# The expert stage fetches its token rows through an on-chip table instead of from a scattered copy

### What is the reference?

```python
D_MODEL, SEQ, N_EXPERTS, D_EXPERT, TOP_K = 1024, 1024, 32, 512, 2

def hierarchical_moe(x, wr_g, br_g, wr_e, br_e, w_gate, w_up, w_down):
    T, D = x.shape
    xf = x.astype(jnp.float32)
    pg = jax.nn.softmax(xf @ wr_g.astype(jnp.float32) + br_g.astype(jnp.float32), axis=-1)
    grp = jnp.argmax(pg, axis=-1)
    pg_sel = jnp.take_along_axis(pg, grp[:, None], axis=-1)
    le = (xf @ wr_e.astype(jnp.float32) + br_e.astype(jnp.float32)).reshape(T, N_GROUPS, EXPERTS_PER_GROUP)
    le = jnp.take_along_axis(le, grp[:, None, None], axis=1)[:, 0]
    top_p, top_i = lax.top_k(jax.nn.softmax(le, axis=-1), TOP_K)
    wts = pg_sel * top_p / jnp.sum(top_p, axis=-1, keepdims=True)
    eid = grp[:, None] * EXPERTS_PER_GROUP + top_i
    flat_e = eid.reshape(-1)
    flat_t = jnp.repeat(jnp.arange(T, dtype=jnp.int32), TOP_K)
    flat_w = wts.reshape(-1)
    order = jnp.argsort(flat_e)
    se, st, sw = flat_e[order], flat_t[order], flat_w[order]
    counts = jnp.bincount(flat_e, length=N_EXPERTS)
    starts = jnp.cumsum(counts) - counts
    pcounts = (counts + MOE_BLOCK - 1) // MOE_BLOCK * MOE_BLOCK
    pends = jnp.cumsum(pcounts)
    pstarts = pends - pcounts
    slot = pstarts[se] + jnp.arange(T * TOP_K) - starts[se]
    n_slots = -(-(T * TOP_K) // MOE_BLOCK) * MOE_BLOCK + N_EXPERTS * MOE_BLOCK
    slot_tok = jnp.full((n_slots,), T, jnp.int32).at[slot].set(st)
    slot_w = jnp.zeros((n_slots,), x.dtype).at[slot].set(sw.astype(x.dtype))
    nblk = n_slots // MOE_BLOCK
    blk_e = jnp.minimum(jnp.searchsorted(pends, jnp.arange(nblk) * MOE_BLOCK, side="right"), N_EXPERTS - 1)
    xpad = jnp.concatenate([x, jnp.zeros((1, D), x.dtype)], axis=0)
    xb = xpad[slot_tok].reshape(nblk, MOE_BLOCK, D)

    def expert_block(args):
        xe, e = args
        h = jax.nn.silu(xe @ w_gate[e]) * (xe @ w_up[e])
        return h @ w_down[e]

    yb = lax.map(expert_block, (xb, blk_e)).reshape(n_slots, D)
    out = jnp.zeros_like(xpad).at[slot_tok].add(yb * slot_w[:, None])
    return out[:T]

# in trunk_layer, last layer:
h2_l = (rms_norm(x, norm2_g) * (1 + sc2_l) + sh2_l).reshape(B * L, D)
y = hierarchical_moe(h2_l, *moe_args)
return x + g2_l * y.reshape(B, L, D), None
```

### What was edited?

The normalised rows are stored in token order to a plain `normed_rows`, at the start of the fifth block. VectorE, TensorE and ScalarE build `table` (128 x 58): entry [lane, block] is the token of row `block * 128 + lane`, by a product of one-hot lanes and one-hot blocks times the token number, and zero for rows that no token has. In the sixth block GpSimd, no longer ScalarE, fetches each step's 128 rows with an indirect DMA whose row numbers are a column of the table; in the loop it first copies the column. The zero fill of `expert_in` is gone. The order of the steps comes from a new formula, which gives the same alternation of single and paired steps, and the loop has at least one trip.

```diff
-        NX = 21 + NE + 2
-        x_rows = nc.dram_tensor("expert_in", (NX * P, D), F32).ap()
+        NX = 21 + NE + 5
+        xn_dram = nc.dram_tensor("normed_rows", (L, D), F32).ap()
...
-            for rows in (x_rows, y_dram):
-                sp.dma_start(rows.rearrange("(p b) (a n) -> p (b a) n", p=P, n=256),
-                             zrow.unsqueeze(1).broadcast_to([P, NX * D // 256, 256])).then_inc(s2_fill, 16)
+            sp.dma_start(y_dram.rearrange("(p b) (a n) -> p (b a) n", p=P, n=256),
+                         zrow.unsqueeze(1).broadcast_to([P, NX * D // 256, 256])).then_inc(s2_fill, 16)
...
         @b5.sync
+            for t in range(NT):
+                sp.dma_start(xn_dram[t * P:(t + 1) * P, :], xn[t]).then_inc(s5_xn, 16)
             sp.wait_ge(s5_ex, 1)
...
         @b5.gpsimd
-            for n, slot in enumerate((slot1, slot2)):
-                pool.wait_ge(s5_slot, n + 1)
-                for t in range(NT):
-                    e.indirect_dma_start(x_rows[:, :], bass.IndirectOffsetOnAxis(ap=slot[:, t:t + 1], axis=0),
-                                         xn[t], None).then_inc(s5_rows, 16)
...
         @b5.scalar
+            act.wait_ge(s5_tab, 1)
+            nc.scalar.activation(table, psum[:, 4, 0:NB], ACT.Copy).then_inc(s5_table, 1)
...
         @b5.vector
+            for n, sf in enumerate((slf1, slf2)):
+                at_slot = sf.unsqueeze(2)
+                chain(e.tensor_tensor(above[:, n], at_slot.broadcast_to([P, NT, NB + 1]),
+                                      blk_edge.unsqueeze(1).broadcast_to([P, NT, NB + 1]), ALU.is_ge))
+                e.tensor_tensor(blk_id[:, n], above[:, n, :, 0:NB], above[:, n, :, 1:NB + 1], ALU.subtract)
+                chain(e.tensor_reduce(blk_no[:, n], above[:, n], AX.X, ALU.add))
+                chain(e.tensor_scalar(blk_no[:, n], blk_no[:, n], -float(P), float(P), ALU.mult, ALU.add))
+                chain(e.tensor_tensor(lane[:, n], sf, blk_no[:, n], ALU.add))
+                chain(e.tensor_tensor(blk_id[:, n], blk_id[:, n], tok_col.broadcast_to([P, NT, NB]), ALU.mult))
+                e.tensor_tensor(row_hot[:, n], lane[:, n].unsqueeze(2).broadcast_to([P, NT, P]),
+                                lane_row.unsqueeze(1).broadcast_to([P, NT, P]), ALU.is_equal).then_inc(s5_lane, 1)
...
         @b5.tensor
+            for n in range(2):
+                pe.wait_ge(s5_lane, n + 1)
+                for t in range(NT):
+                    last = nc.tensor.matmul(psum[:, 4, 0:NB], row_hot[:, n, t], blk_id[:, n, t],
+                                            start=n + t == 0, stop=n * NT + t == 2 * NT - 1)
+            last.then_inc(s5_tab, 1)
...
         @b6.gpsimd
+            def rows_in(s):
+                b = rows_of(s)
+                if isinstance(b, int):
+                    which = table[:, b:b + 1]
+                else:
+                    which = loop_rows
+                    col = table[:, bass.ds(b, 1)]
+                    nc.gpsimd.tensor_tensor(loop_rows, col, loop_zero, ALU.add).then_inc(s6_col, 1)
+                    pool.wait_ge(s6_col, s - NS)
+                    nc.gpsimd.tensor_tensor(loop_mark[:, bass.ds(s - NS, 1)], epst, epst, ALU.add)
+                nc.gpsimd.indirect_dma_start(xg, None, xn_dram[:, :], bass.IndirectOffsetOnAxis(ap=which, axis=0)
+                                             ).then_inc(s6_xg, 16)
+
+            pool.wait_ge(s5_table, 1)
+            pool.wait_ge(s5_xn, 16 * NT)
+            rows_in(0)
+            for s in range(1, NS + 1):
+                pool.wait_ge(s6_X, s)
+                rows_in(s)
             n = trips(pool)
+            with pool.Fori(0, n) as i:
+                pool.wait_ge(s6_X, i + (NS + 1))
+                rows_in(i + (NS + 1))
...
         @b6.scalar
-            def rows_in(s):
-                act.dma_start(xg, row_block(x_rows, rows_of(s))).then_inc(s6_xg, 16)
...
             def step(s):
                 gate(s)
                 tokens(s + 1)
-                rows_in(s + 2)
                 if not isinstance(s, int) or s:
                     result(s - 1, None if isinstance(s, int) and s == 1 else (s - 1) * 16)
                 hidden(s)
 
-            act.wait_ge(s5_rows, 16 * 2 * NT)
-            rows_in(0)
             tokens(0)
-            rows_in(1)
```

More of the change, by code:

```diff
@@ L881, in _ @@
             sp.wait_ge(s2_zrow, 1)
-            for rows in (x_rows, y_dram):
-                sp.dma_start(rows.rearrange("(p b) (a n) -> p (b a) n", p=P, n=256),
-                             zrow.unsqueeze(1).broadcast_to([P, NX * D // 256, 256])).then_inc(s2_fill, 16)
+            sp.dma_start(y_dram.rearrange("(p b) (a n) -> p (b a) n", p=P, n=256),
+                         zrow.unsqueeze(1).broadcast_to([P, NX * D // 256, 256])).then_inc(s2_fill, 16)
             sp.wait_ge(s2_pw, 16)
-            sp.wait_ge(s2_fill, 32)
+            sp.wait_ge(s2_fill, 16)
         @b2.gpsimd
@@ L1998, in trunk @@
         NF = len(FULL_R)
[L1999 to L2004, removed]
+        singles = [("rank", r) for r in FULL_R]
+        pairs = [("rank", PAIR_R[i], PAIR_R[i + 1]) for i in range(0, len(PAIR_R), 2)]
+        NS = len(singles) + len(pairs)
+        STEPS6, done_pairs = [], 0
+        for i in range(NS):
+            if (i * len(pairs) + 20) // NS > done_pairs:
+                STEPS6.append(pairs[done_pairs])
+                done_pairs += 1
+            else:
+                STEPS6.append(singles[i - done_pairs])
+        WIDTH = [len(u) - 1 for u in STEPS6]
+        NF = len(FULL_R)
         FULL_ROW = len(PAIR_R) * 64
@@ L2008, in first_row @@
         def first_row(s):
-            r = STEPS6[s][0]
+            kind, r = STEPS6[s][0:2]
             return (r - 12) * 64 if r >= 12 else FULL_ROW + (r - 1) * P
@@ L2041, in trunk @@
         exs, loop_e, loop_n = at(203, NE, dt=I32), at(203.25, NE + 1, dt=I32), at(203.5, 1, dt=I32)
+        NB = NX
+        table, loop_rows, loop_mark = at(193, NB, dt=I32), at(193.5, 1, dt=I32), at(193.75, NE + 3)
+        loop_zero = at(193.53125, 1, dt=I32)
+        loop_y = at(193.5625, NE + 1, dt=I32)
+        row_hot, blk_id, above = at(32, 2, NT, P), at(57, 2, NT, NB), at(60.75, 2, NT, NB + 1)
+        blk_edge, lane_row, tok_col = at(184.25, NB + 1), at(181, P), at(185, NT, 1)
+        blk_no, lane = at(185.125, 2, NT), at(185.25, 2, NT)
         fifth = ExitStack()
@@ L2053, in trunk @@
         s5_gt, s5_rk, s5_hot, s5_exf = sems5("gt rk hot exf")
+        s5_xn, s5_lane, s5_tab, s5_table = sems5("xn lane tab table")
         FT = FE // P
@@ L2060, in trunk @@
         s6_G, s6_U, s6_D = sem("s6_G"), sem("s6_U"), sem("s6_D")
-        s6_xg = sem("s6_xg")
+        s6_xg, s6_col = sem("s6_xg"), sem("s6_col")
         gw = expert_w_gate.rearrange("a e (p k) f -> p (a e) (k f)", p=P)
@@ L2071, in trunk @@
                 if u >= 0:
-                    order6 += [(kind, u, h) for h in range(len(STEPS6[u]))]
+                    order6 += [(kind, u, h) for h in range(WIDTH[u])]
         place6 = {k: (i % NR, i // NR + 1, order6[i - NR] if i >= NR else None) for i, k in enumerate(order6)}
@@ L2080, in expert_in @@
             slot, n, before_ = place6[kind, s, h]
-            r = STEPS6[s][h]
+            r = STEPS6[s][1 + h]
             ex = sp.value_load(exs[0:1, r:r + 1], min_val=0, max_val=NE - 1)
@@ L2105, in _ @@
             e.memset(ones5, 1.0)
+            e.memset(loop_zero, 0)
             e.memset(gpad, NEG)
@@ L2113, in _ @@
             e.iota(rev_col, [[0, 1]], base=NE - 1, channel_multiplier=-1, **f)
+            e.iota(blk_edge, [[P, NB + 1]], base=0, channel_multiplier=0, **f)
+            e.iota(lane_row, [[1, P]], base=0, channel_multiplier=0, **f)
+            e.iota(tok_col, [[P, NT]], base=0, channel_multiplier=1, **f)
             e.iota(e_col, [[0, 1]], base=0, channel_multiplier=1, **f).then_inc(s5_iota, 1)
-            for n, slot in enumerate((slot1, slot2)):
-                pool.wait_ge(s5_slot, n + 1)
-                for t in range(NT):
-                    e.indirect_dma_start(x_rows[:, :], bass.IndirectOffsetOnAxis(ap=slot[:, t:t + 1], axis=0),
-                                         xn[t], None).then_inc(s5_rows, 16)
+            e.iota(loop_y, [[1, NE + 1]], base=LOOP_ROW // P - 1, channel_multiplier=0, **f).then_inc(s5_iota, 1)
+            pool.wait_ge(s5_iota, 2)
+            e.iota(loop_y[:, 0:1], [[0, 1]], base=first_row(NS - 1) // P, channel_multiplier=0, **f).then_inc(s5_iota, 1)
         @b5.scalar
@@ L2251, in _ @@
             e.tensor_copy(loop_e[0:1, 1:1 + NE], blkf[0:1])
-            r = STEPS6[NS - 1][0]
+            r = STEPS6[NS - 1][1]
             e.tensor_copy(loop_e[0:1, 0:1], exf[0:1, r:r + 1])
-            e.tensor_copy(loop_n[0:1], bend[0:1, NE - 1:NE]).then_inc(s5_loop, 1)
+            e.tensor_scalar(loop_n[0:1], bend[0:1, NE - 1:NE], 1.0, None, ALU.max).then_inc(s5_loop, 1)
         @b5.tensor
@@ L2322, in rows_of @@
         def rows_of(s):
```

(26 more changed lines are left out.)

### What did one profiled run look like?

One profiled execution on the slowest core, in us unless ns is written; L12 is line 12 of the kernel. 1 busy time (PEld: TensorE's weight loads), 2 busy tenths in 40 slices (PEclk: granted clock), 3 DMA queues, 4 the chain that ended last, 5 costly groups with the idle time before them and its releaser, 6 DMA issues. The chain is left out here.

```text
span 1824.3 us, 22095 instructions
## 1 busy us (share of the span) xinstructions
PE 1497.3 (82%) x8704; PEld 808.6 (44%) x8704; DVE 710.6 (39%) x1095; ACT 401.4 (22%) x783; POOL 405.6 (22%) x403
## 2 busy tenths in 40 slices
PE   3999999989998956249899970499999999999930
PEld 0644566474544433148884440244444333344410
DVE  2267495735556544545583234011111111011117
ACT  3201112134443433115221120111111111111114
POOL 0000002416657565315650003000000000000026
PEclk9899999989999966669899995699999999999965
DMA  9533200029994001130220006999999999998755
GB/s 354 209 111 139 81 1 1 0 72 349 348 348 157 1 9 42 41 49 6 94 84 23 0 6 269 389 419 426 427 427 427 427 427 429 426 417 335 291 196 184
DMA packets 138991, 384.92 MB, mean 211 GB/s; under 512 B 41951, under 2 KB 102526, under 8 KB 122373
## 3 DMA queue, kind: packets, MB, share of 16 engines
q1 hardware_dynamic: 126794, 339.50, 48.5%
q10 hardware_dynamic: 7488, 27.27, 3.7%
q0 software_dynamic: 4608, 16.78, 2.5%
HBM read 296.22 MB, written 87.30 MB: 210 GB/s over the span
## 5 line engine op out<-in xcount | busy, mean ns | idle before, releaser
L2455 PE MATMUL psum<-arena 128*64 128x512 f32 (+1 forms) x1680 | 533.9, 601 | 29.0 <-DMA arena<-in_expert_w_up 17.8
L2455 PEld LDWEIGHTS psum<-arena 128*64 128x64 f32 (+1 forms) x1680 | 206.4, 162 | 320.3 <-issue 306.0
L804 PE MATMUL psum<-arena 128*128 128x512 f32 (+1 forms) x416 | 167.2, 559 | 1.0 <-DVE arena L256 1.0
L900 POOL TENSOR_TENSOR arena<-arena 128x512 f32<-128x512 f32 x112 | 145.2, 1319 | 90.7 <-DVE arena L918 67.3
L2419 DVE TENSOR_TENSOR arena<-arena,psum 128x512 f32<-128x512 f32 x25 | 17.2, 687 | 367.1 <-PE psum L2455 367.1
L2540 POOL DMA_INDIRECT arena<-expert_out,small x16 | 19.0, 1187 | 633.8 <-PEq L2598 629.8
L381 DVE TENSOR_REDUCE q_hl<-psum 128x1 fp32r<-128x1280 f32 x64 | 94.6, 1478 | 73.1 <-PE psum L373 73.1
L804 PEld LDWEIGHTS psum<-arena 128*128 128x128 f32 x416 | 79.1, 194 | 88.6 <-issue 80.8
L1971 PE MATMUL psum<-arena 128*128 128x512 f32 x256 | 110.4, 593 | 1.7 <-ACT arena L1833 0.8
L967 ACT ACTIVATE arena<-psum 128x512 f32<-128x512 f32 x160 | 86.8, 598 | 79.2 <-PE psum L1014 79.2
L2366 ACT ACTIVATE arena<-psum,small 128x128 f32<-128x128 f32 x104 | 39.1, 456 | 267.1 <-PE psum L2447 267.1
(11 more groups left out here) (360 smaller groups left out, 1871.0 us busy)
## 6 DMA issues: line engine op xcount, KB each, us to landing
arena<-in_expert_w_gate SPq DMA_DIRECT2D x35, 2048.0 KB, 26.5
arena<-in_expert_w_up SPq DMA_DIRECT2D x35, 2048.0 KB, 29.4
arena<-in_expert_w_down SPq DMA_DIRECT2D x35, 2048.0 KB, 28.1
expert_in<-small SPq DMA_DIRECT2D x1, 28160.0 KB, 85.8
expert_out<-small SPq DMA_DIRECT2D x1, 28160.0 KB, 167.4
arena<-in_mod_w SPq DMA_DIRECT2D x24, 1024.0 KB, 6.8
arena<-expert_in ACTq DMA_DIRECT2D x27, 512.0 KB, 10.2
expert_out<-small ACTq DMA_DIRECT2D x25, 512.0 KB, 10.0
```

The lines of the kernel that those rows point to most:

```text
L804: last = nc.tensor.matmul(b[:, 0:nt], w[:, k, i * P:(i + 1) * P], hT[:, k, t0:t0 + nt], **flags)
L900: nc.gpsimd.tensor_tensor(acc[:, p % 2, b], acc[:, p % 2, b], pT[:, order2(p, j, b) % 8], ALU.add).then_inc(s2_add, 1)
L2455: last = nc.tensor.matmul(psum[r, bank, :], lhs[:, k, r], w.rearrange("p (k f) -> p k f", k=n)[:, k, cols], start=k == 0, stop=k == n - 1)
```

### What were the times without the change?

| what | before |
|---|---|
| median of three timed runs | 1822.58 us |
| profiled execution, its own time | 1826.13 us |
| profiled execution, span of the trace | 1824.3 us |
| TensorE busy | 1497.3 us (82%) |
| VectorE busy | 710.6 us (39%) |
| ScalarE busy | 401.4 us (22%) |
| GpSimd busy | 405.6 us (22%) |
| mean granted TensorE clock | 0.906 |
| DMA, whole span | 384.92 MB, mean 211 GB/s |
| weight loads of the experts | 105 of 2048 KB |

### What happened to the run time?

The edit saved 1.2% of the run time.

The changed kernel takes 1801.40 us (median of four runs, 1796.43 to 1802.41) against 1823.59 us (four runs, 1817.88 to 1826.91). The ratio is 0.9876, with a 95% interval from 0.9845 to 0.9907, so the change is faster by 22 us. The profiled execution has a span of 1799.3 us against 1824.3 us.

The account below looks back on a forecast made before the run. The prediction took the expert stage to be bound by DMA, with the gain set by TensorE's earlier start: 1822.6 - 20 = 1802 us, between 1792 and 1815 us.

Parts of the forecast that it names:

- The stage is bound by DMA: Expert stage, 1400 to 1500 us: DMA engines busy at a share of 1.01, moving 427 GB/s; TensorE has time to spare.
- The scatters hold the start: Start of the expert stage, before: scatters (8.4 MB) share DMA with weight loads (10.5 MB); TensorE starts after 54.9 us idling.
- the load issued at 1160.3 us: Start of the expert stage, before: the prediction took this as the sixth weight load, issued only then.
- The table costs 9 us on VectorE: Routing: added table work moves the end of VectorE's work from 1117.6 to 1126 us.
- four operations of 0.7 us and one of 1024 elements: Table work per choice on VectorE, with two short operations besides: 4.3 us in all, at 0.42 us per 256 elements.
- The first gather lands after 12 us: Start of the sixth block: first gather goes out near 1129 us, lands some 12 us later, if like the direct load.
- TensorE's start was forecast 20 us earlier: Start of the expert stage: TensorE starts near 1142 us instead of 1161.9 us, the whole gain of 20 us.
- The weight stream could be 26 us ahead: Start of the expert stage: the ring of nine slots then fills until TensorE frees one, so only TensorE's 20 us count.
- The steps after the start keep their speed: Expert steps: order, sizes and traffic unchanged; each gather has about 20 us to land; the extra GpSimd work fits beside.
- the feared 24.1 us: Rival, expert steps: every gather needs this long, TensorE waits about 3 us in most of 25 steps; about 1845 us; slower 0.07.
- The zero fill costs nothing where it was: Removed zero fill: it lay in a stage that waits for no DMA; no gain was counted for it.
- The sum: Whole kernel: 1822.6 - 20 = 1802 us, from TensorE's earlier start alone.

Follow-up runs that it names:

- All six variants: The changed kernel with one edit each: scatters back, narrow scatters, zero fill back, late first gather, late weight loads, early TensorE; 1797.62 to 1832.76 us.

### Why was the prediction right in its time, and where its reason missed?

The main cause: the expert stage (the sixth block) is bound by one stream of weight loads at 427 GB/s, and the sixteen scatters of token rows at the end of the routing (the fifth block) put some 24 us into that stream: 19.6 us of bytes (8.39 MB at 427 GB/s) and 3.6 to 4.9 us more of holes, stretches in which the stream moved less, than the changed kernel has. The largest, 3.8 us, lay between 1150 and 1160 us, while the next weight loads were held until the scatters had landed. TensorE's last wait for weights came 24.1 us earlier without them. With only the scatters put back into the changed kernel it took 1832.8 us, 36 us more than without; that is more than they cost before, as the first rows then also came later and the full ring stopped the stream. With only the zero fill of the scattered copy put back it stayed within noise (1800.3 us). 3.3 us of the gain were lost at the end of the kernel.

Point by point:

- The stage is bound by DMA: right. Between 1400 and 1500 us the engines moved 427 GB/s before and after. The Trainium skill, page "HBM Reference", section "Specifications (TRN2)", has about 425 GB/s for a core that streams alone; the trace agrees. TensorE waited for weights five times (17.8 us in all before, 14.3 us after, from 1180 to 1640 us).
- The scatters hold the start: right. Before, TensorE idled 54.9 us ahead of the first expert step; after, 12.6 us, as the products of the table lie between. One row was misread: the load issued at 1160.3 us is the seventh, the sixth went out 1.1 us ahead of it, at 1159.2 us (the second of a pair of records from 1113.91 us that ends 45.67 us later). After, the sixth goes out at 1123.1 us.
- The table costs 9 us on VectorE: about right, it was 8.0 us (its last operation came 1121.33 - 1060.3 = 61.0 us after the routing block's start, 53.1 us before). The working was loose: four operations of 0.7 us and one of 1024 elements at 0.42 us per 256 are already 4.5 us for each choice, and not 4.3, before the two short ones.
- The first gather lands after 12 us: 11.2 us. TensorE's start was forecast 20 us earlier; counted from the first weight load it is 23.1 us earlier.
- The weight stream could be 26 us ahead, but the ring of nine weight buffers is full until TensorE frees one, so that TensorE's 20 us is the gain: this step missed. The ring did not stop the stream (at least 424 GB/s in each window from 1110 to 1160 us, 390 in the next), and TensorE's start did not set the end: with the first gather left out TensorE started 12 us earlier and the time did not move (ratio 0.9874 against 0.9876). It was the stream's lead, 24.1 us, that counted. A late start does cost: with the first gather delayed so that TensorE started 10.2 us later, the time rose to 1813.7 us; 9.9 us of this are the holes that the full ring then made. Holding the weight loads alone, with TensorE starting on time, raised it to 1809.3 us.
- The steps after the start keep their speed: right for the steps, as no gather was waited for again (median landing 10.9 us, against 10.3 us for the direct loads; the feared 24.1 us were those of sixteen scatters queued together). The Trainium skill, page "DMA: Bandwidth & Descriptors", section "Issuing engines are not separate DMA queues", has all transfers on the same 16 engines, interleaved, whichever engine issues them; the near equality of 10.9 and 10.3 us agrees.
- The end of the kernel had no term in the sum: it cost 3.3 us. From the last down product to the last block's first load it is 13.6 us before and 16.0 us after, and the last block takes 61.0 and 61.8 us. All six variants have about the same total, 77.5 to 78.5 us, so it belongs to what they share with the changed kernel. The traces place most of it: the last store of results is issued 0.6 us later behind its copy (the changed kernel reads the row number from a table first), and from that store's landing (2.7 us after its issue before, 2.6 us after) to the next load it is 0.4 us before and 2.6 us after. What lengthens the end of the block was not tried.
- The zero fill costs nothing where it was: right. With it put back, the routing block started no later. That its stage waits for no DMA was not quite so: TensorE waits there once, 3.9 us before and 3.8 us after, for a small weight load issued just ahead of the fill.

The sum came out at 1802 us for a measured 1801.4 because misses cancel, which is luck: the gain at the start was 4 us larger than forecast and the end gave 3.3 us back.

One thing stays open: how much the two holding experiments cost. Holding the weight loads costs 10 us by the ratios, with intervals that allow from 1 to 20, and 7.7 us counted from the changed kernel with only the zero fill put back, which was timed in the same series; the profiled execution shows 4.3 us at the last wait and 5.9 us at the last down product. The delayed gather costs 14 us by the ratios and 11.5 us counted from the kernel with the fill; its profiled execution shows 9.6 us and 12.5 us.

### What carries over to other kernels?

Where a ring of buffers keeps one stream running, count what is put into the stream (bytes at its rate) and where it stands empty, from its first load on; the time at which the computing engine starts matters only if it is late enough to leave the ring full. DMAs that GpSimd issues just ahead of a block's end may hold every other engine's next loads, so look at when the first load of the next block is issued and what had landed by then. A small transfer that starts a stage seems cheapest when issued ahead of the large ones, not beside them; here this rests on comparing a direct load with gathers, and no run moved the same transfer alone.

### What did the runs show of the hardware?

- The end of the block waited for GpSimd's DMAs to land and not for SyncE's. SyncE, whose program waits for no scatter, issued its next load at 1159.2 us where the last scatter was issued at 1133.3 us and took about 24.2 us to land; with 2.1 MB of scatters instead of 8.4 MB these were 1139.6 us, 1129.0 us and 8.9 us, so in both it went on 1.7 us after the landing. Without scatters SyncE went on at 1123.1 us, when its own five weight loads, issued from 1105.0 us on (10.5 MB, 24.6 us at 427 GB/s), were still under way.
- The same 512 KB of rows took 3.3 us when ScalarE issued them 0.7 us ahead of the next weight load, and 11.2 and 11.4 us as a gather of GpSimd beside weight loads. By the fit in the Trainium skill, page "DMA: Bandwidth & Descriptors", section "Anatomy of one DMA — SWDGE (gpsimd) path", which is for DMAs that GpSimd issues, 2.0 us plus the bytes at 436 GB/s, an estimate for this size is 3.2 us. The gathers beside weight loads took more than three times that; no run has a gather on idle DMA engines. The 3.3 us of the direct load, which another engine issued, are near it.
